# Two column chunks of the input projection change their turn, and the buffers of later weights change with them

### Which function is being tuned?

```python
h = rms_norm(x, g_mix)
proj = h @ w_in                       # all columns of the input projection
qa, ka, va, ra, ga_low, qb, kb, vb = split(proj)
log_a = log_sigmoid(ga_low @ w_gla_gate_up + b) / 16
oa = gla_chunked(qa, ka, va, log_a)                       # gated linear attention, 4 heads
oa = rms_norm(oa, g_gla_out) * silu(ra)                   # ra: the opening gates
ob = dilated_mixture(rope(qb), rope(kb), vb)              # windowed attention, 8 heads
x = x + concat(oa, ob) @ w_out
x = x + peer(rms_norm(x, g_peer), w_q, sub_keys, u, v)    # 8 x 16 experts of 16384 per token
x = x + (p @ w_ple_proj) * sigmoid(rms_norm(x, g_ple) @ w_ple_gate)
out = rms_norm(x, g_final)
```

### Which lines change?

The opening gates' chunks move in the list of units from places 24 and 25 to places 8 and 9, and the chunks of the own span's values (`C_GV`) become units 22 to 25; the key parts `kx` start at unit 14 instead of 12. The gates' second chunk is loaded into input tiles that are free once the first projection is done; two loads of earlier tokens (tiles 6 and 7) come later in exchange. Both gate chunks are split early: ScalarE after its copy of unit 1, VectorE ahead of the masked copies into `attn`. Silu and the gain of the gates move up to unit 22 and 23. The outputs of the heads, so far both pairs before unit 24, are made before unit 25 (first pair) and after the first partial output projection (second pair). All four output chunks now have their first half multiplied before the opened heads are turned. The second query chunk is split in the expert stage, and output, query and last gate weights have other places.

```diff
--- before.py
+++ after.py
@@ -74,7 +74,7 @@
 ANGLES = KEYTOK + ROT
 FIRST_W = CW + RANK
 CHUNK = KD * CW
-C_GK, C_KB, C_QB, C_GQ, C_VB, C_GV, C_R, C_OUT, C_WQ, C_PLE, C_GATE, C_END = 0, (1, 3), (2, 4), 5, 6, 8, 10, 12, 16, 24, 25, 29
+C_GK, C_KB, C_QB, C_GQ, C_VB, C_R, C_GV, C_OUT, C_WQ, C_PLE, C_GATE, C_END = 0, (1, 3), (2, 4), 5, 6, 8, 10, 12, 16, 24, 25, 29
 W_RING = 3
 FIRST_PLACES = ("L", 0), ("H", 0)
 
@@ -115,14 +115,15 @@
     t, own_span = [("T", i) for i in PREFIX], ("T", OTHER)
     low, high = [("L", i) for i in range(W_RING)], [("H", i) for i in range(W_RING)]
     places = {n: ring(n) for n in range(C_R + 1)}
-    places[C_R + 1] = t[0], t[1]
-    places.update({C_OUT + i: at for i, at in enumerate(((t[2], t[3]), (t[4], ("M", 1)), (("M", 0), ("M", 2)), (t[5], low[1])))})
-
-    raw = (low[2], high[2], low[0], high[0], own_span, t[0], t[2], t[3])
-    rounded = (high[1], t[1])
+    places[C_R + 1] = t[4], t[5]
+    places.update({C_GV + i: at for i, at in enumerate(((low[2], high[2]), (low[0], high[0])))})
+    places.update({C_OUT + i: at for i, at in enumerate(((low[1], ("M", 0)), (high[1], t[5]), (t[0], ("M", 1)), (t[2], ("M", 2))))})
+
+    raw = (t[4], t[1], t[3], low[2], high[2], low[0], high[0], low[1])
+    rounded = (own_span, high[1])
     places.update({C_WQ + h: (raw[h], rounded[h % 2]) for h in range(PH)})
-    places[C_PLE] = t[4], low[0]
-    gate = ((t[5], high[0]), (low[1], own_span), (low[2], t[0]), (high[2], high[1]))
+    places[C_PLE] = t[0], t[3]
+    gate = ((t[2], low[2]), (t[5], high[2]), (t[4], low[0]), (t[1], own_span))
     places.update({C_GATE + i: at for i, at in enumerate(gate)})
     return places
 
@@ -144,6 +145,8 @@
         self.used = {}
 
         self.left = {}
+
+        self.first_left = None
 
     def view(self, place, n, rounded):
         t = self.rings[place[0]][rounded][place[1]]
@@ -165,8 +168,10 @@
 
     def wait_free(self, eng, n, place):
 
-        before = [m for m in range(n) if place in self.places[m]]
-        if before:
+        before = [m for m in range(n) if place in self.places[m] and m != C_R + 1]
+        if n == C_R + 1:
+            eng.wait_ge(*self.first_left)
+        elif before:
             eng.wait_ge(*self.used[before[-1]])
         elif place in self.left:
             eng.wait_ge(*self.left[place])
@@ -180,7 +185,7 @@
     def wait_landed(self, eng, n):
         place = self.places[n][0]
 
-        others = (place[0] == "T" or place in FIRST_PLACES) + (place[0] == "T" and place[1] in PREFIX)
+        others = (place[0] == "T" or place in FIRST_PLACES) + (place[0] == "T" and place[1] in PREFIX and n != C_R + 1)
         loads = sum(1 for m in range(1, n + 1) if self.places[m][0] == place) + others
         eng.wait_ge(self.landed[place], 16 * loads)
 
@@ -375,17 +380,18 @@
 
 
 
-        units = [(C_VB + c, t) for ts in ((0, 1), range(2, KT_TILES)) for c in range(2) for t in ts]
+        units = [(C_VB + c, t) for ts in ((0, 1), (2, 3)) for c in range(2) for t in ts]
+        units += [(C_R, OWN), (C_R + 1, OWN)] + [(C_VB + c, t) for c in range(2) for t in (OWN, OTHER)]
         KX = len(units)
         units += [("kx", k) for k in range(KD)]
-        units += [(C_GV + c, t) for c in range(2) for t in (OWN, OTHER)] + [(C_R, OWN), (C_R + 1, OWN)]
+        units += [(C_GV + c, t) for c in range(2) for t in (OWN, OTHER)]
         U = len(units)
 
         plain = [sum(1 for n, _ in units[:u + 1] if n != "kx") for u in range(U)]
 
         ATT = 8
 
-        X_ORDER = (*PREFIX[KT_TILES - 2:], *PREFIX[:KT_TILES - 2])
+        X_ORDER = (0, 1, 2, 3, 6, 7)
         OUT_ORDER = (4, 5, 6, 7, 0, 1, 2, 3)
         OUT_BANKS = (3, 6, 0, 1)
         NC_ = D // CW
@@ -396,6 +402,7 @@
         for c in range(2):
             W.used.update({C_KB[c]: (m["k_done"], 2 * c + 2), C_QB[c]: (m["q_done"], c + 1)})
         W.left.update({("T", t): (m["kx_done"], KD if t % 2 else HALF_KD) for t in PREFIX})
+        W.first_left = (m["first_done"], NT)
         W.left.update({("M", 0): (m["kx_done"], KD), **{("M", 1 + i): (m["mixed"], AH) for i in range(3)}})
         for u, (n, t) in enumerate(units):
             if n != "kx":
@@ -449,32 +456,34 @@
                         for to, at in ((head, head + ROT), (head + ROT, head)):
                             sp.dma_start(swapped[i][to:to + ROT, :], kT[at:at + ROT, i, :]).then_inc(k_swapped[g], 16)
 
-            for t in PREFIX[KT_TILES - 2:]:
-                load_x_before(t, m["first_done"], NT)
+            W.load(sp, C_R + 1)
             W.load(sp, 4)
             W.load(sp, C_GQ)
             swap_keys(0)
             W.load(sp, C_VB)
             W.load(sp, C_VB + 1)
             swap_keys(1)
+            W.load(sp, C_R)
             sp.dma_start(g_peer, a["g_peer"].partition_broadcast(P)).then_inc(m["peer_in"], 16)
 
             sp.wait_ge(m["q_ready"], 1)
             sp.wait_ge(m["k_ready"], AP_)
             sp.dma_start(bias, a["logmult"]).then_inc(m["tables_in"], 16)
             sp.dma_start(g_gla, a["g_gla"].partition_broadcast(P)).then_inc(m["tables_in"], 16)
-            W.load(sp, C_GV)
             for t in (0, 1):
                 load_x_before(t, m["unit_done"], units.index((C_VB + 1, 1)) + 1)
-            W.load(sp, C_GV + 1)
             for t in (2, 3):
                 load_x_before(t, m["unit_done"], units.index((C_VB + 1, 3)) + 1)
-            for n in (*range(C_R, C_OUT + 4), *range(C_WQ, C_WQ + 5)):
+            W.load(sp, C_GV)
+            for t in (6, 7):
+                load_x_before(t, m["unit_done"], units.index((C_R + 1, OWN)) + 1)
+            W.load(sp, C_GV + 1)
+            for n in range(C_OUT, C_WQ + 5):
                 W.load(sp, n)
 
             sp.wait_ge(*W.left["T", OWN])
             sp.dma_start(keys, a["keysT"]).then_inc(s["keys_in"], 16)
-            for n in range(C_WQ + 5, C_GATE + 2):
+            for n in (*range(C_WQ + 5, C_PLE), C_GATE + 1, C_PLE, C_GATE):
                 W.load(sp, n)
 
         def gpsimd(pool):
@@ -570,16 +579,16 @@
             def copy_unit(u):
 
                 n, t = units[u]
-                if n < C_GV:
+                if n < C_R:
 
                     act.wait_ge(m["k_ready"], ((t + 1) * AW - 1) // KEYTOK + 1)
                 act.wait_ge(m["unit_done"], plain[u])
-                if n < C_GV:
+                if n < C_R:
                     dst = v_att[:, t, (n - C_VB) * CW:(n - C_VB + 1) * CW]
-                elif n < C_R:
+                elif n < C_GV:
+                    dst = opened[:, (n - C_R) * CW:(n - C_R + 1) * CW]
+                else:
                     dst = v_own[:, t - OWN, (n - C_GV) * CW:(n - C_GV + 1) * CW]
-                else:
-                    dst = opened[:, (n - C_R) * CW:(n - C_R + 1) * CW]
                 A(dst, ps[:, u % 2, 0:CW], ACT.Copy, scale=rstd_n[:, t:t + 1]).then_inc(m["unit_copied"], 1)
 
             def kx_part(k):
@@ -589,7 +598,7 @@
                     .then_inc(m["kx_hi"], 1)
 
             def x_before_hi(t):
-                act.wait_ge(W.landed["T", t], 32)
+                act.wait_ge(W.landed["T", t], 48 if ("T", t) == W.places[C_R + 1][0] else 32)
                 A(x_before[t][0], x_before_raw[t], ACT.Copy).then_inc(m["xb_hi"], 1)
 
             def keys_hi():
@@ -626,11 +635,11 @@
                 A(probs[h % 2], probs[h % 2], ACT.Exp, bias=low[:, h:h + 1], scale=float(AD) ** -0.5,
                   accum_out=den[:, h:h + 1]).then_inc(m["exped"], 1)
 
-            def square_heads():
-
-                for h in range(GH):
-                    c, j = h // 2, h % 2
-                    act.wait_ge(m["o_done"], GP)
+            def square_heads(c):
+
+                act.wait_ge(m["o_done"], c + 1)
+                for h in (2 * c, 2 * c + 1):
+                    j = h % 2
                     if h:
 
                         act.wait_ge(m["o_summed"], h)
@@ -663,41 +672,39 @@
                 if 0 <= i < AP_ and place == 1:
                     normal(2 * i + 1)
                 if u == ATT + 2 * AH:
-                    W.hi(act, C_OUT + 1)
                     W.hi(act, C_OUT + 2)
-                    square_heads()
+                    W.hi(act, C_OUT + 3)
                 if units[u][0] == "kx":
                     kx_part(u - KX)
                 else:
                     copy_unit(u)
+                if u == 1:
+                    W.hi(act, C_R)
+                    W.hi(act, C_R + 1)
+                if u == U - 1:
+                    square_heads(0)
                 gate_decays(u)
-                if u in (2, 3):
-                    x_before_hi(X_ORDER[u - 2])
                 if u == 5:
                     keys_hi()
+                if u in (6, 7):
+                    x_before_hi(X_ORDER[u - 6])
+                if u in (8, 9):
+                    x_before_hi(X_ORDER[u - 6])
+                if u == 10:
                     W.hi(act, C_GV)
-                if u in (6, 7):
-                    x_before_hi(X_ORDER[u - 4])
-                if u == 8:
```

(71 more changed lines are left out.)

### Where does the old version spend its time?

How to read it: one execution, slowest core, us unless ns; L and a number is a source line. 1 busy time by engine, 2 the same in 40 slices (tenths; PEclk the granted TensorE clock), 3 DMA queues, 4 the chain that set the end, 5 groups by cost and what they waited for, 6 DMA issues and landing times.

```text
span 660.9 us, 7089 instructions; the slowest of 8 cores (652.7 to 660.9 us)
## 1 busy us (share of the span) xinstructions
PE 521.0 (79%) x2422; PEld 338.4 (51%) x2422; DVE 402.4 (61%) x892; ACT 297.4 (45%) x638; POOL 204.9 (31%) x165
## 2 busy tenths in 40 slices
PE   8998999999999438768867767777777765875885
PEld 5987899999998314324324324323323332432354
DVE  3647668655478656558557557558558568555555
ACT  4452736654545323444443444443543544535423
POOL 0009522320000323234334234334334343353610
PEclk9999999999999767997998997987998989978779
DMA  8996044135387999999999999999999999999930
GB/s 215 266 341 220 13 165 166 67 128 191 129 319 260 315 333 316 347 344 326 336 330 340 338 343 340 324 340 339 318 347 342 340 340 333 344 338 340 329 139 32
DMA packets 37093, 182.28 MB, mean 276 GB/s; under 512 B 3889, under 2 KB 12482, under 8 KB 17218
## 3 DMA queue, kind: packets, MB, share of 16 engines
q0 software_dynamic: 18752, 134.23, 59.6%
q1 hardware_dynamic: 18306, 47.61, 21.7%
HBM read 180.91 MB, written 0.52 MB: 275 GB/s over the span
## 4 chain that ended last, share of the span: by engine, by line
PE 38%; DMA 33%; DVE 16%; ACT 6%; SPq 4%; issue 2%; POOL 0%; DVEq 0%; ACTq 0%; POOLq 0%
DMA x_rows<-in_experts,x_expert 31%; PE ps L1716 14%; PE ps L974 8%; DVE x_rows L1616 5%; PE ps L983 3%; PE ps L1180 3%; DMA x<-in_x_own 3%; PE ps L1780 2%; SPq L410 2%; DVE big L194 2%; PE ps L1690 1%; DVE w_L L194 1%; PE ps L1267 1%; ACT x_diag L1440 1%; ACT x_weight L1434 1%
## 5 line engine op out<-in xcount | busy, mean ns | idle before, releaser
L1716 PE MATMUL ps<-x_rows,x_diag 128*128 128x512 f32 x508 | 270.5, 666 | 105.2 <-ACT x_diag L1440 104.9
L1616 DVE CUSTOM_DVE_ANT_0 x_rows<-x_rows,xg 128x1024 f32<-128x1024 f32 x128 | 155.9, 1223 | 136.6 <-DMA x_rows<-in_experts,x_expert 135.3
L1396 POOL DMA_INDIRECT x_rows<-in_experts,x_expert x126 | 149.9, 1190 | 253.1 <-PE ps L1716 240.7
L1716 PEld LDWEIGHTS ps<-x_rows,x_diag 128*128 128x128 f32 x508 | 97.6, 210 | 232.3 <-ACT x_diag L1440 151.0
L1431 ACT ACTIVATE x_acts<-x_dots,s_norm 128x1 f32<-128x1 f32 x128 | 37.7, 294 | 216.7 <-DVE x_dots L1616 215.7
L974 PE MATMUL ps<-w_H,big 128*128 128x256 f32 x320 | 60.9, 286 | 0.8 <-ACT m_late_raw L583 0.8
L1440 ACT ACTIVATE x_diag<-s_ident,x_weight 128x128 f32<-128x128 f32 x127 | 51.0, 401 | 4.1
L974 PEld LDWEIGHTS ps<-w_H,big 128*128 128x128 f32 x320 | 50.8, 191 | 1.7 <-ACT m_late_raw L583 1.0
L974 PE MATMUL ps<-w_L,big 128*128 128x256 f32 x160 | 45.3, 283 | 0.0
L1434 ACT ACTIVATE x_weight<-x_gate,x_acts 128x1 f32<-128x1 f32 x128 | 37.7, 295 | 4.2
L194 DVE TENSOR_TENSOR w_L<-w_L_raw,w_H 128x2048 fp32r<-128x2048 f32 x12 | 28.7, 2393 | 10.4 <-ACT w_H L190 10.4
(11 more groups left out here) (323 smaller groups left out, 809.6 us busy)
## 6 DMA issues: line engine op xcount, KB each, us to landing
w_L_raw<-in_w_chunks SPq DMA_DIRECT2D x14, 1024.0 KB, 6.7
big_raw<-in_w_chunks SPq DMA_DIRECT2D x9, 1024.0 KB, 9.7
big_raw<-in_xT SPq DMA_DIRECT2D x8, 512.0 KB, 8.7
big_raw<-in_x_before SPq DMA_DIRECT2D x6, 512.0 KB, 7.6
w_H_raw<-in_w_chunks SPq DMA_DIRECT2D x3, 1024.0 KB, 9.2
x_rows<-in_experts,x_expert POOLq DMA_INDIRECT x126, 13.2
m_late_raw<-in_x_before SPq DMA_DIRECT2D x3, 512.0 KB, 11.6
hT_raw<-in_x_before SPq DMA_DIRECT2D x2, 512.0 KB, 14.0
```

The source lines that it names most:

```text
L1396: nc.gpsimd.indirect_dma_start(rows[i % RING][:], None, a["experts"], bass.IndirectOffsetOnAxis(ap=expert[:, i:i + 1], axis=0))\
L1616: V.tensor_tensor_reduce(out=u, in0=u, in1=xg[:], scale=1.0, scalar=0.0, op0=ALU.mult, op1=ALU.add, accum_out=dots[:, i:i + 1]).then_inc(m ...
L1716: return mm(ps[:, 4 + half, :], diag[i % DIAG][:], rows[i % RING][:, halves[half]], start=(i == 0), stop=(i == LAST - 1), skip_group_check ...
```

### How long did it take before?

| | before |
|---|---|
| time, median of 3 (lowest to highest) | 660.99 us (659.06 to 662.47) |
| the profiled execution: its own time, its span | 663.13 us, 660.9 us (slowest of 8 cores, 652.7 to 660.9) |
| TensorE busy | 521.0 us, 79% |
| VectorE, ScalarE, GpSimd busy | 402.4, 297.4, 204.9 us |
| rows gathered by GpSimd's queue | 134.23 MB, 59.6% of the 16 DMA engines' span |
| DMA rate from 231 us on, until the last two slices | 324 to 348 GB/s in each of the 40 slices |
| splitting one chunk | ScalarE 1.9 us (mean 1908 ns), VectorE 2.2 to 2.4 us (mean 2393 ns) |
| last unit ends, low part of the opened heads ends | 198.25 us, 204.23 us |
| output projection's last matmul ends, first gather issued | 211.90 us, 222.71 us |
| DMA loads issued at 211.9 us or later, before the first gather is issued | 4 chunks and two small tables |

### Did it help?

New time over old: 1.0108, so slower.

| | before | after |
|---|---|---|
| time, median (lowest to highest) | 660.30 us, 4 runs (659.06 to 662.47) | 668.59 us, 4 runs (668.19 to 668.82) |
| ratio, 95% interval | | 1.0108 (1.0081 to 1.0135) |
| profiled execution: time, span | 663.13 us, 660.9 us | 668.38 us, 666.1 us |
| first gather issued (mean of the 8 cores) | 221.84 us | 228.05 us |
| from there to the end (mean of the 8 cores) | 435.24 us | 433.74 us |

The change made the kernel slower by 1.1%, about 7 us. Executions in which the cores of one die showed a lower granted clock than the others are left out of every median and ratio in this document. In both profiles core 0 is the slowest, so its rows can be laid side by side.

A forecast was written before the change was run, and what follows sets the result against it. TensorE was taken to set the pace up to the last unit, DMA in the gather behind it. Waits of 2.4 and 1.8 us, less 2 to 3 us of gather relief, left plus 1.5 to 2 us: 662.8 us, range 658.5 to 667.

The forecast's parts named there:

- Two splits and the table load ahead of the first exponential: ScalarE before the decays: first exponential at about 107.9 instead of 105.45, copy of unit 2 later, TensorE plus 2.4 us.
- Masked copies behind two more splits: VectorE before the first scores: two splits, 4.5 us, delay the masked copies; slack of 2.7 us leaves plus 1.8 us.
- Sum of the middle: Both early waits together: 4.2 us lost by unit 8, not given back by the following TensorE-bound units.
- The tail about even: End of the mixing stage: silu and twelve matmuls leave, second pair's outputs, squares and root steps follow; within 1 us.
- The gather gives back 2 to 3 us: DMA-paced gather: weights load earlier, fewer bytes queue ahead of its first row; relief near one chunk, 2 to 3 us.
- the strongest way to the other side: Earlier loads empty the queue before the first gather: first row 5 us sooner, tail wins 1 us, kernel near 657 us.

### Why was the prediction wrong?

It said 662.8 us within 658.5 to 667, most likely no difference; the kernel took 668.59 us, 1.0108 of before. It had the two waits that make up most of the loss, with their places and sizes, and it was wrong in what follows a wait and in what the gather gives back.

The main cause of the outcome: the gates' two weight chunks are split early, by ScalarE between its copy of unit 1 and the exponentials, by VectorE ahead of the masked copies. There neither engine had the slack, and TensorE, which sets the pace, waits 3.11 us instead of 0.80 us for a copy, runs at a granted clock of 0.64 after it, and waits 1.78 us for the masked copies. With these four splits moved to later gaps, and nothing else, the kernel took 1.0018 of before (0.9998 to 1.0038) instead of 1.0108.

- *Two splits and the table load ahead of the first exponential: plus 2.4 us.* Right: 2.31 us. Both chunks had landed in time, so ScalarE filled its old gap with them.
- *Masked copies behind two more splits: plus 1.8 us.* Right: 1.78 us. Without VectorE's two splits there the wait was gone, and with them alone 1.84 us of delay came back.
- *Sum of the middle 4.2 us, and nothing in the following units gives it back.* Nothing gave it back, but this sum failed on size. It counted the waits and put what follows a wait at nothing: unit 4 took 4.58 us instead of 3.13 us, since after 3 us without work the clock was 0.64. The term of the first wait was 3.8 us, not 2.4. The stretch from the first scores to the last unit lost another 0.67 us, some 0.4 us of it a new wait for the low part of the second value chunk, for which the sum has no term. Counted from unit 3's end and with the second pair's outputs set off, the first scores were late by 5.5 us, the last unit by 6.2 us.
- *The tail about even, within 1 us.* Right, plus 0.37 us: twelve matmuls fewer behind the last wait, but the second pair's outputs, their squares and the root's small steps lie behind the last unit.
- *The gather gives back 2 to 3 us, as fewer bytes queue ahead of its first row.* The first half came true and the second did not follow from it. The gather ran near the 340 GB/s that the forecast took, at 316 to 347 GB/s in each slice before. The first dot product came 12.90 us after the first gather's issue before and 8.67 us after, mean of 8 cores: 4.2 us sooner. By the tenth row that lead was gone (42.91 and 43.43 us), and from the first issue to the end the gather took 435.24 us before and 433.74 us after: 1.5 us back, where the single cores spread from 430 to 438 us. On core 0, the slowest in both profiles, it gave back nothing (438.16 and 438.19 us). The prediction left out what the change puts into the same place. The last gate chunk is loaded at 235.4 us, among the rows, instead of 221.3 us, ahead of them; and the second query chunk's low part, made right when the first descriptors are written, stretches the first gather's instruction from 1.20 to 2.98 us. With that chunk split ahead of the expert stage, both were undone: the first dot product came at 12.07 us, but the tenth at 41.28 us, the gather took 432.39 us, and the ratio was 1.0063 (1.0030 to 1.0096); together with the late gate splits it was 0.9986 (0.9964 to 1.0008). Which of the two costs the time stays open.

The sum behind the strongest way to the other side does not come out either: 4.2 us less 5 us less 1 us from 661 us is 659 us, not 657 us. The 2 to 3 us of relief are counted twice in it.

On core 0 the rows give 6.60 us at the first gather and nothing behind it. That is inside the interval of the ratio (5.3 to 8.9 us); the profiled executions differ by 5.25 us, since the one after reached the end of unit 3 1.36 us earlier. The mean of the eight cores, from unit 3's end to the end of the kernel, is 549.92 us before and 555.19 us after, 5.27 us, a little under the interval. What the medians show beyond the rows (8.3 us) may be scatter between executions; no row accounts for it.

### What carries over to other kernels?

Work that is moved early is not free because the bottleneck engine doesn't do it: look in the timeline for the gap that it is to fill on its own engine, and for what in that queue the bottleneck waits for next. Here the same four splits cost about 6 us in one place; made two or three units later on ScalarE, and right behind the masked copies on VectorE, they left no wait of TensorE in the rows. Price a new wait of the matmul engine with the slower clock that can follow it, as a range: here nothing to 2.4 us behind a wait of 3.1 us. Judge what a moved load gives to a stage that DMA paces by the stage's last row and not by its first: here the first row came 4.2 us sooner and the tenth no sooner. A long vector subtraction beside the first descriptors of a gather delays the rows behind the first; what that alone costs at the end was not settled here.

### What did the runs show of the hardware?

- A wait of 3.11 us in busy work was followed by a lower clock in most cases, not in all. In the three profiled kernels that have it, 24 cores in all, the unit behind it (3.13 us at a granted clock of 1.00) took 4.28 to 4.64 us on fifteen cores (0.64 on core 0 of the kernel after, 0.41 us for a matmul of 0.28 us), 5.49 us on seven (0.50 throughout, the level of 1.2 GHz), and 3.13 us on two, where the clock stayed at 1.00.
- The wait of 0.8 us at the same place was never followed by a longer unit (40 cores of five kernels, 3.13 or 3.14 us). Behind the wait of 1.8 us before the scores 23 of 24 cores lost nothing more, and one lost 1.57 us, at a granted clock of 0.61 over the next 4.4 us.
- An indirect gather's instruction on GpSimd lasted until about 1.1 us after a VectorE subtraction of 128x2048 words that ran beside it: 2.98 us instead of 1.20 us, on all cores; the sixth instruction took 2.40 us instead of 0.94 us when the subtraction was moved there, and ended 0.8 us after it. The Trainium skill, "SBUF — State Buffer", section "SBUF: two separate sides", says that VectorE operations with two inputs in SBUF and GpSimd operations that read SBUF exclude each other for a whole instruction; the subtraction has two such inputs, and these lengths agree.
